# Neighbourhood attention over 8-by-16 token tiles in a stored token order, with the query copies on GpSimd

**Trace summary.** How to read it: one execution, slowest core, us unless ns; L and a number is a source line. 1 busy time by engine, 2 the same in 40 slices (tenths; PEclk the granted TensorE clock), 3 DMA queues, 4 the chain that set the end, 5 groups by cost and what they waited for, 6 DMA issues and landing times.

```text
span 1126.1 us, 18412 instructions; the slowest of 8 cores (1124.4 to 1126.1 us)
## 1 busy us (share of the span) xinstructions
PE 1076.0 (96%) x5755; PEld 532.5 (47%) x5866; DVE 583.1 (52%) x1003; ACT 540.7 (48%) x969; POOL 39.6 (4%) x56
## 2 busy tenths in 40 slices
PE   3899989999997999999999999999999999999998
PEld 2445456666544544444444444444444444444443
DVE  3577867777666544444444464616070707070707
ACT  3588879888697322222222346151606060606060
POOL 0000010000230000000000000000000000000000
PEclk9999999999999999999999999999999999999999
DMA  8685631351292942222100740040404040404007
GB/s 264 206 209 187 180 76 35 62 97 34 40 197 61 193 69 38 38 38 38 22 17 1 224 75 1 1 75 1 76 1 75 1 75 1 75 1 76 1 1 299
DMA packets 28284, 89.01 MB, mean 79 GB/s; under 512 B 2592, under 2 KB 15008, under 8 KB 21920
## 3 DMA queue, kind: packets, MB, share of 16 engines
q0 software_dynamic: 7072, 36.96, 20.1%
q1 hardware_dynamic: 21120, 50.86, 14.6%
HBM read 110.10 MB, written 12.58 MB: 109 GB/s over the span
## 4 chain that ended last, share of the span: by engine, by line
PE 85%; ACT 5%; issue 4%; DVE 3%; DMA 1%; ACTq 0%; SPq 0%; DVEq 0%
PE ps L804 20%; PE ps L816 20%; PE ps L740 15%; PE ps L754 5%; PE ps L781 5%; PE ps L551 4%; PE ps L577 3%; PE ps L517 3%; PE ps L751 2%; PE ps L512 2%; PE ps L590 1%; PE ps L608 1%; DMA arena<-w_qkv 1%; ACT arena L946 1%; PE ps L460 1%
## 5 line engine op out<-in xcount | busy, mean ns | idle before, releaser
L1255 DVE TENSOR_TENSOR arena<-ps,arena 128x512 f32<-128x512 f32 x256 | 176.6, 691 | 255.9 <-PE ps L816 224.3
L804 PE MATMUL ps<-arena 128*128 128x512 bf16 x1004 | 221.6, 379 | 1.1
L816 PE MATMUL ps<-arena 128*128 128x512 bf16 x1003 | 221.2, 379 | 1.1
L1012 ACT ACTIVATE arena<-ps 128x512 f32<-128x512 f32 x128 | 76.3, 596 | 242.6 <-PE ps L804 242.2
L740 PE MATMUL ps<-arena 128*128 128x512 bf16 x752 | 179.9, 379 | 0.8
L816 PEld LDWEIGHTS ps<-arena 128*128 128x128 bf16 x1024 | 100.4, 98 | 120.7
L804 PEld LDWEIGHTS ps<-arena 128*128 128x128 bf16 x1024 | 100.0, 98 | 121.0
L978 ACT ACTIVATE arena<-ps,vec 128x512 f32<-128x512 f32 x96 | 66.0, 687 | 179.5 <-PE ps L740 179.5
L1220 DVE TENSOR_TENSOR arena<-arena,ps 128x512 f32<-128x512 f32 x96 | 66.0, 688 | 130.5 <-PE ps L754 93.2
L740 PEld LDWEIGHTS ps<-arena 128*128 128x128 bf16 x768 | 75.1, 98 | 90.4
L921 ACT ACTIVATE arena<-ps 128x512 bf16<-128x512 f32 (+1 forms) x184 | 86.4, 557 | 6.2 <-PE ps L577 5.5
(11 more groups left out here) (121 smaller groups left out, 968.1 us busy)
## 6 DMA issues: line engine op xcount, KB each, us to landing
arena<-xT SPq DMA_DIRECT2D x22, 1024.0 KB, 10.2
arena<-w_ff POOLq DMA_DIRECT2D x16, 1024.0 KB, 13.2
arena<-w_gate POOLq DMA_DIRECT2D x8, 1024.0 KB, 10.8
y<-arena SPq DMA_DIRECT2D x15, 512.0 KB, 2.9
arena<-w_qkv SPq DMA_DIRECT2D x6, 1024.0 KB, 15.1
xscratch<-arena SPq DMA_DIRECT2D x64, 64.0 KB, 2.1
arena<-xscratch SPq DMA_DIRECT2D x2, 2048.0 KB, 27.7
arena<-nabias POOLq DMA_DIRECT2D x4, 832.0 KB, 9.0
```

What stands on the lines that cost most here:

```text
L804: ins = e.matmul(ff_bank(g)[:], lhsT=w1s[s][:, k, fc * 128:(fc + 1) * 128], rhs=h2T[:, k, tb * 512:(tb + 1) * 512], start=(k == 0), stop=( ...
L816: ins = e.matmul(ff_bank(g)[:], lhsT=w2s[s][:, fc, d * 128:(d + 1) * 128], rhs=aTs[s][:, fc, tb * 512:(tb + 1) * 512], start=(fc == 0), st ...
L1012: e.activation(out=t, in_=ff_bank(48 * grp + i)[:], func=AF.Relu).then_inc(a_rl, 1)
L1255: e.tensor_tensor(out=x1[tb][:, d, :], in0=ff_bank(g)[:], in1=x1[tb][:, d, :], op=ALU.add).then_inc(v_f2, 1)
```

**Old kernel.**

- time, three runs: 1127.59, 1128.85, 1285.49 us; median 1128.85
- the profiled execution's own time: 1127.65 us
- its span on the slowest core (all cores): 1126.1 us (1124.4 to 1126.1)
- TensorE (PE) busy: 1076.0 us, 96%
- PE weight loads (PEld) busy: 532.5 us, 47%
- VectorE (DVE) busy: 583.1 us, 52%
- ScalarE (ACT) busy: 540.7 us, 48%
- GpSimd (POOL) busy: 39.6 us, 4%
- chain that ended last: PE 85%, ACT 5%, issue 4%, DVE 3%, DMA 1%
- first matmul of the attention's scores: 158.3 us

**Computes.**

```python
# z = rmsnorm(x) @ w_in, split in q, k, v (8 heads x 64), Fourier input, memory query, gates
qa, ka = rmsnorm(q), rmsnorm(k)                       # per head
# query (r, c) sees rows rs(r)..rs(r)+7 and columns cs(c)..cs(c)+15, clamped inside the grid
rs = clip(r - 4, 0, 56); cs = clip(c - 8, 0, 48)
s = einsum(qa, ka) / 8 + rpb[h, dr, dc]               # relative position bias, per head
s = where(key in window, s, -1e30)
y_na = (softmax(s) @ v) @ w_na_o
y_f  = real(fft2(u over (4096 positions, 128 channels of a group))) @ w_f
y_mem = cross_attention(rmsnorm(mq), 256 memory tokens) @ w_mem_o
x = x + (sig(g0) * y_na + sig(g1) * y_f + sig(g2) * y_mem) @ w_out
x = x + relu(rmsnorm(x) @ w_ff1) ** 2 @ w_ff2
```

**Patch.** The 4096 tokens of a batch item are stored in another order, set on the host (`stored_tokens`), so that every second stored token of a block of 256 makes a tile of 8 rows by 16 columns (or 4 rows by 32 columns in the lower part, which is read by keys only in the last two tiles). A key tile is read as a strided weight (`tile_of`, a step of 2 elements). A query tile takes 64 tokens from each of two neighbouring key tiles; it needs 4 key tiles, 3 for two and 5 for two of the 16, so 64 in place of 78 per pair of heads. The query copies to the zeroed buffer become 44 strided copies per pair of heads on GpSimd, in place of two on VectorE. The bias tables are two: an edge table of 32 chunks in one buffer and an inner table of 24 chunks in two, in place of one table of 26 chunks. The copy to `oT` is two copies per step. The row and column transforms follow the stored order: each bank of the column transform is copied out in three pieces, where it was three in the first of four blocks and two in the others. Some loads and projections change their place.

```diff
-NA_NCH = 13
-
-
-def na_band(tl):
-
-    if tl < 2:
-        return 0, 4, 4 * tl
-    return tl - 2, 5, 8
+NE, NI = 16, 12
+
+
+
+OCT = (((0, 24), (8, 16)), ((32, 56), (40, 48)))
+
+
+def stored_tokens():
+
+    pos = np.arange(4096)
+    j, i = pos // 32, pos % 32
+    side = np.where(j < 64, j // 8 % 2, j // 4 % 2)
+    row = np.where(j < 64, j // 16 * 8 + j % 8, j // 8 * 4 + j % 4)
+    return row, np.array(OCT)[side, i // 16, i % 2] + i % 16 // 2
...
+def key_tiles(tl):
+
+    if tl < 4:
+        first = 0 if tl < 2 else 12
+        return [first + c for c in ((3, 0, 1), (1, 2, 3))[tl % 2]] + ([16, 17] if tl >= 2 else [])
+    rb, s = (tl - 4) // 4, tl % 4
+    return [4 * b + c for b in (rb, rb + 1) for c in ((s - 1) % 4, s)]
+
+
+def first_chunk(tl):
+
+    return (0, 3, 6, 11)[tl] if tl < 4 else (0, 4, 8, 4)[tl % 4]
+
+
+def tile_parts(tl):
+
+    if tl < 4:
+        return [(0 if tl < 2 else 7, 2 * (tl % 2) + n) for n in range(2)]
+    rb, s = (tl - 4) // 4, tl % 4
+    return [(2 * rb + 1, s), (2 * rb + 2, s)]
...
-         + _mixed(_K2[:2], _Q2[:2], _vt(12, 2)) + _mixed(_K2[2:], _Q2[2:]) + _mixed(_Q3[:2], _K3[:2], _vt(14, 2))
-         + _mixed(_Q3[2:], _K3[2:], [("k", 4, 0), ("k", 4, 2)]) + _vt(16, 2))
+         + _mixed(_K2[:2], _Q2[:2], _vt(12, 2)) + _mixed(_K2[2:], _Q2[2:]) + _Q3 + _mixed(_K3[:2], _K3[2:], _vt(14, 2))
+         + [("k", 4, 0), ("k", 4, 2)] + _vt(16, 2))
...
+        nabe = reg(W0 + 26624, 4096).rearrange("p (c q) -> p c q", c=2 * NE)
+        nabi = [reg(o, 3072).rearrange("p (c q) -> p c q", c=2 * NI) for o in (W0 + 14592, W0 + 38912)]
...
+        def tile_of(tokens, f):
+
+            return tokens[:, 256 * (f // 2) + f % 2:256 * (f // 2) + 256:2]
+
+        def own_part(base, grp, s):
+
+            o = base + 512 * (grp // 2) + 128 * (grp % 2)
+            if s % 2:
+                o += 128 * (s - 1)
+                return oTf[:, o:o + 128].rearrange("p (r x) -> p r x", r=4)[:, :, 16:32]
+            o, step = o + s // 2, 257 - s
+            return oTf[:, o:o + 2 * step].rearrange("p (h z) -> p h z", h=2)[:, :, 0:128].rearrange("p h (r x) -> p h r x", r=4)[:, :, :, 0:16:2]
...
-            e.wait_ge(p_it, len(ITEMS))
-            e.dma_start(out=ftab, in_=tab_d).then_inc(d_tab, 16)
             for i in range(32):
                 e.wait_ge(a_x, i + 1)
                 for c2 in range(2):
-                    e.dma_start(out=xsc_d[i + 32 * c2].rearrange("a j e -> (a j) e"), in_=Xr[i % 4][c2 * 64:(c2 + 1) * 64, :]).then_inc(d_xo[i % 4], 16)
+                    e.dma_start(out=xsc_d[pair_column(i, c2)].rearrange("a j e -> (a j) e"), in_=Xr[i % 4][c2 * 64:(c2 + 1) * 64, :]).then_inc(d_xo[i % 4], 16)
+            e.wait_ge(v_pm, 64)
+            e.dma_start(out=ftab, in_=tab_d).then_inc(d_tab, 16)
             e.wait_ge(p_o, 64)
...
-                    e.wait_ge(v_pm, 48)
+                    e.wait_ge(v_pm, 52)
...
+            def copy_queries(hp, hh):
+
+                pr = (H0, H1)[hh]
+
+                src = QT[pr, hp, :].rearrange("p (b h f r x) -> p b h f r x", b=4, h=2, f=2, r=4)
+                dst = qzz[hp % 2][pr, :, hh, :]
+                for edge in range(2):
+
+                    rows, tile = src[:, 3 * edge, :, edge, :, :], dst[:, 2 * edge:2 * edge + 2, :]
+                    e.tensor_copy(out=tile[:, :, 64:128].rearrange("p h (r x) -> p h r x", r=4), in_=rows[:, :, :, 16:32])
+                    for t in range(2):
+                        for h in range(2):
+                            par = (t + h) % 2
+                            e.tensor_copy(out=tile[:, t, 32 * h:32 * h + 32].rearrange("p (r x) -> p r x", r=4), in_=rows[:, h, :, par:16:2])
+                inner = dst[:, 4:16, :].rearrange("p (b s) q -> p b s q", s=4)
+                for half in range(2):
+                    rows, to = src[:, half:half + 3, :, 1 - half, :, :], inner[:, :, :, 64 * half:64 * half + 64]
+                    for h in range(2):
+                        ins = e.tensor_copy(out=to[:, :, 2 * h + 1, :].rearrange("p b (r x) -> p b r x", r=4), in_=rows[:, :, h, :, 16:32])
+                    for t in range(2):
+                        for h in range(2):
+                            par = (t + h) % 2
+                            ins = e.tensor_copy(out=to[:, :, 2 * t, 32 * h:32 * h + 32].rearrange("p b (r x) -> p b r x", r=4), in_=rows[:, :, h, :, par:16:2])
+                ins.then_inc(g_qc, 1)
...
-            e.dma_start(out=nab[0], in_=nab_d[0]).then_inc(d_nab[0], 16)
+            e.dma_start(out=nabe, in_=nabe_d[0]).then_inc(d_nabe, 16)
             e.wait_ge(p_it, LAST_Q + 1)
             e.memset(qzf[0].bitcast(F32), 0.0).then_inc(g_qz, 1)
+            e.wait_ge(g_qz, 1)
+            e.wait_ge(v_it, LAST_Q + 1)
+            copy_queries(0, 0)
+            e.wait_ge(p_ss, NBLK)
+            e.dma_start(out=nabi[0], in_=nabi_d[0]).then_inc(d_nabi[0], 16)
+            copy_queries(0, 1)
             e.wait_ge(p_it, len(ITEMS))
+            e.dma_start(out=nabi[1], in_=nabi_d[1]).then_inc(d_nabi[1], 16)
+            e.wait_ge(g_qc, 2)
             e.memset(qzf[1].bitcast(F32), 0.0).then_inc(g_qz, 1)
+            e.wait_ge(g_qz, 2)
             for hp in range(1, 4):
-                if hp == 1:
-                    e.wait_ge(v_it, len(ITEMS))
-                    e.wait_ge(v_h, 8 * NBLK)
-                else:
-                    e.wait_ge(v_pm, 16 * (hp - 1))
-                e.dma_start(out=nab[hp % 2], in_=nab_d[hp]).then_inc(d_nab[hp % 2], 16)
-            e.wait_ge(v_qz, 8)
+                e.wait_ge(v_pm, 16 * (hp - 1) + 4)
+                e.dma_start(out=nabe, in_=nabe_d[hp]).then_inc(d_nabe, 16)
+                if hp >= 2:
+                    e.wait_ge(p_s, SB[16 * (hp - 1)])
+                copy_queries(hp, 0)
+                copy_queries(hp, 1)
+                if hp < 3:
+                    e.wait_ge(v_pm, 16 * hp)
+                    e.dma_start(out=nabi[(hp + 1) % 2], in_=nabi_d[hp + 1]).then_inc(d_nabi[(hp + 1) % 2], 16)
+            e.wait_ge(g_qc, 8)
...
             def scores(n):
                 hp, tl = n // 16, n % 16
-                b0, nb, voff = na_band(tl)
+                tiles = key_tiles(tl)
                 if tl == 0:
-                    e.wait_ge(v_qz, 2 * hp + 2)
-                for j in range(nb):
+                    e.wait_ge(g_qc, 2 * hp + 2)
+                for j, f in enumerate(tiles):
                     use = SB[n] + j // 2
                     if j % 2 == 0 and use >= 4:
                         e.wait_ge(a_e, use - 3)
-                    f = b0 + j
-                    ins = e.matmul(ps[SCORE_BANKS[use % 4]][:, (j % 2) * 256:(j % 2) * 256 + 256], lhsT=KT[:, hp, f * 128:(f + 1) * 128],
+                    ins = e.matmul(ps[SCORE_BANKS[use % 4]][:, (j % 2) * 256:(j % 2) * 256 + 256], lhsT=tile_of(KT[:, hp, :], f),
                                    rhs=qzz[hp % 2][:, tl].rearrange("p h q -> p (h q)"), start=True, stop=True)
-                    if j % 2 == 1 or j == nb - 1:
+                    if j % 2 == 1 or j == len(tiles) - 1:
                         ins.then_inc(p_s, 1)
...
+            def bias_exp_edge(hp, piece):
+                if piece == 0:
+                    e.wait_ge(d_nabe, 16 * (hp + 1))
+                c = slice(8 * piece, 8 * piece + 8)
+                e.activation(out=nabe[:, c, :], in_=nabe[:, c, :], func=AF.Exp).then_inc(a_nabe, 1)
+
             def bias_exp(hp, piece):
                 if piece == 0:
-                    e.wait_ge(d_nab[hp % 2], 16 * (hp // 2 + 1))
-                c = slice(*((0, 7), (7, 14), (14, 20), (20, 26))[piece])
-                e.activation(out=nab[hp % 2][:, c, :], in_=nab[hp % 2][:, c, :], func=AF.Exp).then_inc(a_nab, 1)
+                    e.wait_ge(d_nabi[hp % 2], 16 * (hp // 2 + 1))
+                c = slice(8 * piece, 8 * piece + 8)
+                e.activation(out=nabi[hp % 2][:, c, :], in_=nabi[hp % 2][:, c, :], func=AF.Exp).then_inc(a_nabi, 1)
...
-                    e.activation(out=oT[:, hp, tl * 128:(tl + 1) * 128], in_=psb[OUT_BANKS[par]][:, 512:640], func=AF.Copy).then_inc(a_ot, 1)
+                    for half, (grp, c) in enumerate(tile_parts(tl)):
+                        dst = own_part(2048 * hp, grp, c)
+                        src = psb[OUT_BANKS[par]][:, 512 + 64 * half:576 + 64 * half]
+                        src = src.rearrange("p (r x) -> p r x", r=4) if c % 2 else src.rearrange("p (h r x) -> p h r x", h=2, r=4)
+                        ins = e.activation(out=dst, in_=src, func=AF.Copy)
+                    ins.then_inc(a_ot, 1)
...
+                if s < 3:
+                    bias_exp(0, s)
+                if s // 16 < 3 and 8 <= s % 16 < 11:
+                    bias_exp(s // 16 + 1, s % 16 - 8)
                 if s // 16 < 3 and s % 16 >= 12:
-                    bias_exp(s // 16 + 1, s % 16 - 12)
+                    bias_exp_edge(s // 16 + 1, s % 16 - 12)
...
-            src = bank[pr, :].rearrange("p (w j) -> p w j", j=16)
```

(102 more changed lines are left out.)

48 lines of the change are left out of this document (12 added, 36 removed).

**Outcome.** About level: a run takes 0.43% less time than it did.

The changed kernel takes 1122.24 us (median of 5 runs, 1121.92 to 1124.67) against 1128.27 us before on the same chip: a ratio of 0.9957, 95% interval 0.9943 to 0.9971. That is 6.0 us less by the medians and 4.9 by the ratio, a small gain clear of noise, inside 2%.

What follows compares the result with a forecast made beforehand. TensorE and ScalarE were taken to bound the attention almost equally. A gain of 5 to 8 us there, against about 2 us in the column transform and perhaps 1 to 2 at the attention's start, gave 1125 us, between 1110 and 1146.

Steps and rivals of the forecast that it cites:

- TensorE and ScalarE bound the attention about equally: Attention: in 30 us TensorE is busy 27.9 us and ScalarE 26.9; 5 to 8 us expected from the stage.
- ScalarE gains nothing: Attention: 21 us of exponentials saved on ScalarE, 12 us of copies and 14 us of bias pieces added, +5 us.
- The mis-sized term: Attention, ScalarE: copying to oT in two halves costs 0.18 us more a step, 12 us over 64 steps.
- The bias pieces: Attention, ScalarE: 24 pieces of about 1.1 us in place of 12 of at most 1.0, 14 us more.
- The 5 us charged to ScalarE: Attention: net ScalarE addition, in seven of eight steps of a pair's second half, not hidden by two score banks.
- TensorE's 10 us: Attention: 14 score and 28 value matmuls fewer per pair of heads save TensorE 10 us.
- the strongest way to slower: Attention: GpSimd query copies, slowed fourfold, make TensorE wait 10 us ahead of each pair, 1165 us; slower by over 2% 0.12.
- The column transform's third copy: Column transform: a third copy of each bank costs about 2 us.
- The 1 to 2 us kept for the start of the attention: Attention start: projections and first query copies meet it, costing perhaps 1 to 2 us.

**Why the prediction was right, term by term.**

The prediction was 1125 us, some 4 us less than the 1128.85 of then; measured were 1122.24 beside 1128.27. The main cause of the measured outcome: a query tile reads four key tiles in place of five, which alone, in a kernel that leaves out a part of the window and changes nothing else, shortens the attention by 11.8 us (142.3 to 130.5) and the kernel from 1127.66 to 1116.94 us. The changed kernel hands part of that back on ScalarE, whose bias tables more than doubled, so that its attention takes 134.3 us.

**TensorE and ScalarE bound the attention about equally: right, and the step times show where each does.** The prediction expected 5 to 8 us from the attention; it gave 8.0. It had the steps with a bias piece (the exponential of a part of the bias table, on ScalarE) keep their length, since two score banks cannot hide a piece of 1.1 us, and the others fall to TensorE's pace by 0.15 to 0.3 us each. The second eight steps of the first three pairs, with seven bias pieces, took 18.0 us before and 18.0 to 18.3 after; the first eight steps of the later pairs went from about 16.4 to 14.6 us, 0.2 a step. With the bias pieces exponentiated over half their columns, the second eight steps fell to about 15.8 us and the attention to 127.1: the steps with a bias piece go by ScalarE, and half of the columns cost 7.2 us. That two score banks are the reason was not tested.

**ScalarE gains nothing: right in the main, but the sum behind it was 6 us too high.** It had 21 us of exponentials saved, 12 added by the copy to `oT` in two halves and 14 by the bias pieces, so 5 more. ScalarE's busy time in the attention went from 120.7 to 119.6 us, 1 less. The mis-sized term is the copies: with one copy put back, ScalarE's busy time was 117.3 us, 2.3 less and not 12, and the attention 1.4 us shorter. Each half takes 0.28 us, but two in a row overlap and hold ScalarE for 0.21 us from start to start, where one copy of 128 columns held it for 0.16; and for the most part only the steps that ScalarE bounds pay. Taking the mean time of one instruction as the price of two in a row is the step that failed there. The bias pieces came close: 24 of them, 1.13 to 1.19 us each, took 27.9 us beside 11.6 us for 12 before, 16 more. The 5 us charged to ScalarE did not show in the time: the second eight steps of the first three pairs grew by some 0.4 us in all, and the attention's gain came out at the upper end of 5 to 8.

**TensorE's 10 us came out at the right size.** Its busy time in the attention fell by 11.5 us, from 136.7 to 125.2. Four score matmuls took 0.51 us on the chain beside 0.61 for five, eight value matmuls 0.24 beside 0.30 for ten. Reading key tiles as weights at a step of two elements cost nothing that the trace shows: a weight load took 97 ns before and after.

**GpSimd did not slow the kernel, but for a reason that the prediction lacked.** It named contention with VectorE as the strongest way to slower, with 1165 us. The 44 copies of a pair took 12 us and were done well ahead of use, and with nearly all of them left out the attention took 134.2 us. Yet the contention is real: with the old, whole copies of two times 64 x 2048 elements moved to GpSimd and nothing else changed, VectorE's multiplication took 2.02 us in place of 0.69, the attention 144.5 us in place of 142.3, and the kernel 1130.53 us in place of 1127.62. What is consistent with both is the length of one GpSimd instruction: a whole copy lasts 2.1 us; a strided piece lasts 0.26 to 0.47 us on average, and no multiplication of 1024 columns beside such pieces took over 0.84 us; beside another GpSimd instruction of 1.03 us one took 1.31. No run changed the length alone.

**The column transform's third copy cost 0.3 us, not 2.** It took 11.1 us from its first to its last matmul start in place of 10.8. The 1 to 2 us kept for the start of the attention did not show: its first score matmul came at 154.2 to 157.8 us on the eight cores, beside 155.6 to 158.3 before.

**What the prediction did not see: a stop in the gate stage.** On all eight cores TensorE stood still for 0.3 to 2.8 us after the first matmul of the first branch product, and on the slowest core of the profile its clock then fell and the stage took 252.7 us in place of 248.7. With the loads of x, w_out and the first feed-forward weights held back until six branch products were done, the stop was gone on all cores and the stage took 248.4 to 248.7 us. TensorE went on 1.3 to 1.6 us after a packet of code had landed, on every core; with the loads held that packet came some 6 us earlier on the core that was compared. Runtime: NRT & Kernel Launch of the Trainium skill (Instruction fetch mechanics) says that an engine's sequencer fetches its code in blocks over a DMA queue of its own and that crossing a block is mostly hidden; the trace has such packets on a queue of their own, but up to 2.8 us of one was not hidden here, behind busy DMA engines. The medians with and without the held loads differ by 0.8 us, too little to be told from noise.

The step times close the account of the attention. Against the kernel with the tile cut alone, the changed kernel's second eight steps of the first three pairs took 6.0 us more (18.0, 18.3 and 18.0 us beside 16.1 each), which is ScalarE's share. All its other steps took 2.0 us less: 2.5 less where VectorE no longer copies queries (2.05 + 1.73 us in two steps of three pairs, beside 2.52 + 2.09 with the tile cut alone), half a microsecond more in the rest. So 11.8 gained less 6.0 plus 2.0 makes 7.8, and 8.0 was measured. The kernel's time fell by 6.0 us by the medians; where the other 2 us went differs from core to core, the stop in the gate stage among them.

**What to carry to other kernels.**

Where two engines are near their limit, add up what a change removes and adds on each engine, and then ask in which steps the additions stand: work that comes in lumps can be paid in full in the steps where it stands, though the engine idles in others. Price a second short instruction in a row from start to start (0.05 us for the second copy here), not by its mean duration (0.28 us). A change that cuts the work of the loop but grows a table prepared in that loop can give much of its gain back in the preparation, here 6 us of 11.8. When work is moved to GpSimd, look at what VectorE does beside it: one GpSimd instruction of 2.1 us held a two-input VectorE instruction for about its length (2.02 us in place of 0.69), while pieces of 0.26 to 0.47 us left it at 0.84 us or less.

**What the runs showed of the hardware.**

A VectorE multiplication of two SBUF tensors took 2.02 and 1.91 us in place of 0.69 beside two GpSimd copies that took 4.19 us together, while VectorE's operations on PSUM between them kept their 0.16 and 0.29 us.

TensorE can stop, with no semaphore to wait for, where a packet of code lands late: 0.3 to 2.8 us at one place of the program, going on 1.3 to 1.6 us after the packet on each of eight cores, and no stop where the packet had landed 3.7 us or more ahead. On core 5 the stop of 2.2 us was followed by a granted clock of 0.66 in the next 2.5 us, and eight matmuls took 3.00 us where they take 1.89; on two cores that stood for 2.5 and 2.8 us the granted clock stayed at 1.00.

Two ScalarE copies of 64 columns out of PSUM, one right after the other, hold the engine for 0.21 us from start to start, where one of 128 columns held it for 0.16, both in a stretch without idle time.
